# The inverse of a gated delta rule in 64x64 diagonal blocks, and a later start for four zero transfers

## The diff under test

The inverse works on the 64x64 diagonal blocks of each matrix: five levels instead of six, each product 64 rows by 64 columns, those of the upper block on rows and columns 0 to 63 of the array and those of the lower block on 64 to 127, in turn. A sixth step makes the block off the diagonal from the two inverses. The masks and the identity are copied into compact tiles first. The buffers of the inverse shrink to half, and its products go to other banks (U in 2 and 0, T in 4 and 6), so it first waits for the last projection's eviction. ScalarE evicts the transposed matrix in three pieces. The four transfers of zeros wait for w_ps = 2, the second group of products with the inverse, instead of the last projection's eviction. The last averaging steps of the pooling are split over levels 4 and 5.

```diff
@@ gpsimd
-            pl.wait_ge(s["evac"], N_PROJ1)
+            pl.wait_ge(s["w_ps"], 2)
             for part in range(4):
                 pl.dma_start(rows_[:, part * n_rows:(part + 1) * n_rows, :], m3(blank, n_rows)).then_inc(s["zeroed"], 16)
             pl.wait_ge(s["operand"], 8)
             pl.dma_start(kk[:, :, :], keys).then_inc(s["keys_in"], 16)
@@ helpers
+        UP, DN = slice(0, HB), slice(HB, P)
+        U_BANK, T_BANK = (2, 0), (4, 6)
+        def block_of(b0, base, i, rows):
+            return bank(b0 + i // 2, HB, base=base + i % 2 * HB)[rows, :]
...
@@ tensor
-            for l in range(1, 7):
+            IN_TURN = ((0, UP), (2, DN), (1, UP), (3, DN), (2, UP), (0, DN), (3, UP), (1, DN))
+            def on_blocks(b0, base, left, right, c):
+                for i, rows in IN_TURN:
+                    m = tm(block_of(b0, base, i, rows), left[rows, c * DH + i, :], right[rows, c * DH + i, :],
+                           start=True, stop=True)
+                return m
+            pe.wait_ge(s["evac"], N_PROJ1)
+            for l in range(1, 6):
                 for c in range(TB):
                     pe.wait_ge(s["amt"], 2 * l - 1 + c)
-                    for i in range(c * DH, (c + 1) * DH):
-                        m = tm(i4(2)[:, i, :], AmT[l % 2][:, i, :], Tm[:, i, :], start=True, stop=True)
-                    m.then_inc(s["U"], 1)
+                    on_blocks(U_BANK[c], 0, AmT[l % 2], Tm, c).then_inc(s["U"], 1)
                 for c in range(TB):
...
-                    if l < 6:
-                        for i in range(c * DH, (c + 1) * DH):
-                            m = tm(i4(4)[:, i, :], TT[:, i, :], Us[:, i, :], start=True, stop=True)
-                    for i in range(c * DH, (c + 1) * DH):
-                        m = tm(i4(6)[:, i, :], Us[:, i, :], TT[:, i, :], start=True, stop=True)
-                    m.then_inc(s["Tp"], 1)
+                    on_blocks(T_BANK[c], 0, TTc, Us, c)
+                    on_blocks(T_BANK[c], 2 * HB, Us, TTc, c).then_inc(s["Tp"], 1)
+            for c in range(TB):
+                pe.wait_ge(s["amt"], 11 + c)
+                for i in range(DH):
+                    m = tm(block_of(U_BANK[c], 0, i, DN), A21[UP, c * DH + i, :], Tm[UP, c * DH + i, :],
+                           start=True, stop=True)
+                m.then_inc(s["U"], 1)
+            for c in range(TB):
+                pe.wait_ge(s["U_sb"], 11 + c)
+                pe.wait_ge(s["tt_ok"], 11 + c)
+                for i in range(DH):
+                    m = tm(block_of(T_BANK[c], 0, i, UP), Us[DN, c * DH + i, :], TT[DN, c * DH + i, DN],
+                           start=True, stop=True)
+                m.then_inc(s["Tp"], 1)
@@ scalar
-                    A(AnT[:, :, :], i4(4), ACT.Copy).then_inc(s["AnT_sb"], 1)
+                    A(A21[UP, :, :], i4(4)[UP, :, DN], ACT.Copy)
+                    A(AnT[UP, :, :], i4(4)[UP, :, UP], ACT.Copy)
+                    A(AnT[DN, :, :], i4(4)[DN, :, DN], ACT.Copy).then_inc(s["AnT_sb"], 1)
...
-                    A(of(Us, c), of(i4(2), c), ACT.Copy).then_inc(s["U_sb"], 1)
+                    A(by_bank(Us, c, rows), by_bank_ps(U_BANK[c], 0, rows), ACT.Copy).then_inc(s["U_sb"], 1)
+            for c in range(TB):
+                act.wait_ge(s["Tp"], 11 + c)
+                A(by_bank(TT, c, UP, DN), by_bank_ps(T_BANK[c], 0, UP), ACT.Copy).then_inc(s["U_sb"], 1)
@@ vector
+                if n == 11:
+                    masks = cst[:, 2 * P:9 * P].rearrange("p (m n) -> p m n", n=P)
+                    for rows in (UP, DN):
+                        V.tensor_copy(msk[rows, :, :], masks[rows, :, rows])
+                        V.tensor_copy(idc[rows, :], ident[rows, rows])
+                    ch(V.memset(TT[DN, :, UP], 0.0))
...
-                        V.tensor_tensor(of(Tm, c), of(Tm, c), of(i4(4), c), ALU.add).then_inc(s["amt"], 1)
-                    V.tensor_tensor(of(TT, c), of(TT, c), of(i4(6), c), ALU.add).then_inc(s["tt_ok"], 1)
+                    V.tensor_tensor(by_bank(Tm, c), by_bank(Tm, c), by_bank_ps(T_BANK[c], 0), ALU.add)\
+                     .then_inc(s["amt"], 1)
                     if l < 5:
-                        ch(V.tensor_tensor(of(AmT[l % 2], c), of(AnT, c), m3(LMT[l + 2], DH), ALU.mult))
+                        V.tensor_tensor(by_bank(TTc, c), by_bank(TTc, c), by_bank_ps(T_BANK[c], 2 * HB), ALU.add)\
+                         .then_inc(s["tt_ok"], 1)
...
```

More of the change, by code:

```diff
@@ L38 @@
 MH, MD = 8, 64
+HB = 64
 RH = 4
@@ L202, in program @@
         b = [keep]
-        AmT2 = place("AmT2", [NI, P], at=b)
+        C8 = [NI, HB]
+        AmT2 = place("AmT2", C8, at=b)
         rn = place("rn", [DH, T], at=b)
@@ L211, in program @@
         gbc = place("gbc", I8, at=a)
-        AmT = [AmT2, gbc]
+        g_at = [a[0] - 4 * NI * P]
+        AmT = [AmT2, place("AmT1", C8, at=g_at)]
         Dm = place("Dm", I8, at=a)
-        Tm = Dm
         DT = place("DT", I8, at=a)
         X = place("X", I8, at=a)
-        Us = X
+        x_at = [a[0] - 4 * NI * P]
+        Us = place("Us", C8, at=x_at)
         attnT = DT
         An = place("An", I8, at=a)
-        AnT = place("AnT", I8, at=a)
+        AnT = place("AnT", C8, at=a)
+        A21 = place("A21", C8, at=a)
+        Tm = place("Tm", C8, at=a)
+        TTc = place("TTc", C8, at=a)
+        msk = place("msk", [7, HB], at=a)
+        idc = place("idc", [HB], at=a)
         TT = place("TT", I8, at=a)
@@ L576, in program, with blocks, by_bank, by_bank_ps @@
         i4 = lambda b0, n=NI: bank(b0, n * P).rearrange("p (i n) -> p i n", n=P)
+        UP, DN = slice(0, HB), slice(HB, P)
+        U_BANK, T_BANK = (2, 0), (4, 6)
+        def block_of(b0, base, i, rows):
+            return bank(b0 + i // 2, HB, base=base + i % 2 * HB)[rows, :]
+        def blocks(b0, base, rows=slice(0, P)):
+            return bank(b0, 1024).rearrange("p (b n) -> p b n", b=2)[rows, :, base:base + 2 * HB]
+        def by_bank(buf, c, rows=slice(0, P), cols=slice(0, HB)):
+            return buf[rows, c * DH:(c + 1) * DH, cols].rearrange("p (b i) n -> p b i n", b=2)
+        def by_bank_ps(b0, base, rows=slice(0, P)):
+            return blocks(b0, base, rows).rearrange("p b (i n) -> p b i n", n=HB)
+        def over(ap, n):
+            return ap.unsqueeze(1).to_broadcast([ap.shape[0], n, ap.shape[1]])
         @block.tensor
@@ L712, in _ @@
                         pe.wait_ge(s["kv_ready"], 1)
-                    if l < 6:
-                        for i in range(c * DH, (c + 1) * DH):
-                            m = tm(i4(4)[:, i, :], TT[:, i, :], Us[:, i, :], start=True, stop=True)
-                    for i in range(c * DH, (c + 1) * DH):
-                        m = tm(i4(6)[:, i, :], Us[:, i, :], TT[:, i, :], start=True, stop=True)
-                    m.then_inc(s["Tp"], 1)
-            pe.wait_ge(s["tt_ok"], 13)
+                    on_blocks(T_BANK[c], 0, TTc, Us, c)
[13 more added lines that the diff above has]
+                m.then_inc(s["Tp"], 1)
+            pe.wait_ge(s["U_sb"], 13)
             for i in range(DH):
@@ L723, in _ @@
             m.then_inc(s["w_ps"], 1)
-            pe.wait_ge(s["tt_ok"], 14)
+            pe.wait_ge(s["U_sb"], 14)
             for h in range(DH):
@@ L1219, in _ @@
                     act.wait_ge(s["AnT"], 1)
-                    A(AnT[:, :, :], i4(4), ACT.Copy).then_inc(s["AnT_sb"], 1)
+                    A(A21[UP, :, :], i4(4)[UP, :, DN], ACT.Copy)
+                    A(AnT[UP, :, :], i4(4)[UP, :, UP], ACT.Copy)
+                    A(AnT[DN, :, :], i4(4)[DN, :, DN], ACT.Copy).then_inc(s["AnT_sb"], 1)
             for l in range(1, 7):
+                rows = DN if l == 6 else slice(0, P)
                 for c in range(TB):
                     act.wait_ge(s["U"], 2 * l - 1 + c)
-                    A(of(Us, c), of(i4(2), c), ACT.Copy).then_inc(s["U_sb"], 1)
+                    A(by_bank(Us, c, rows), by_bank_ps(U_BANK[c], 0, rows), ACT.Copy).then_inc(s["U_sb"], 1)
+            for c in range(TB):
+                act.wait_ge(s["Tp"], 11 + c)
+                A(by_bank(TT, c, UP, DN), by_bank_ps(T_BANK[c], 0, UP), ACT.Copy).then_inc(s["U_sb"], 1)
             act.wait_ge(s["w_ps"], 1)
@@ L1657, in _ @@
                     dve.wait_ge(s["An_ready"], 1)
-                    ch(V.tensor_tensor(Tm[:, :, :], An[:, :, :], m3(LM0, NI), ALU.mult))
-                    V.tensor_tensor(Tm[:, :, :], Tm[:, :, :], m3(ident[:, :], NI), ALU.add)
+                    for rows in (UP, DN):
+                        m = V.tensor_tensor(Tm[rows, :, :], An[rows, :, rows], over(msk[rows, 0, :], NI), ALU.mult)
+                    ch(m)
+                    V.tensor_tensor(Tm[:, :, :], Tm[:, :, :], over(idc[:, :], NI), ALU.add)
                 if n == 16:
@@ L1665, in _ @@
                     dve.wait_ge(s["AnT_sb"], 1)
-                    V.tensor_tensor(AmT[1][:, :, :], AnT[:, :, :], m3(LMT[1], NI), ALU.mult).then_inc(s["amt"], 2)
```

(30 more changed lines are left out.)

## The computation

```python
# mixer, per head and chunk (the kernel uses chunks of 128 tokens: 2 chunks x 4 heads = 8 matrices)
a_mat = where(strict, (k_beta @ k.T) * decay, 0)           # strictly lower triangular
t_mat = triangular_solve(eye + a_mat, eye, lower=True)     # the inverse
w_vals = t_mat @ v_beta
k_cumdecay = t_mat @ (k_beta * exp(g))
...
x = x + concatenate([o, pool_out]) @ w_out
# expert layer: 8 heads pick 16 of 16,384 experts for each token, by keys
scores = (norm(x) @ w_query) against sub_keys; top 16; softmax -> gates
x = x + (gelu(norm(x) @ expert_down) * gates) @ expert_up
```

## Where the time went without the edit

| what | value |
|---|---|
| time, median of 3 | 1297.37 us |
| profiled execution, own time | 1298.07 us |
| its span | 1296.3 us |
| PE busy | 1278.9 us (99%) |
| DVE, ACT, POOL busy | 963.9, 760.7, 482.6 us |
| mean granted clock | 0.998 |
| DMA of the whole span | 253.00 MB, 195 GB/s |
| DMA in the fourth of 40 slices | 9 tenths or more busy, 386 GB/s |
| weight tiles | 412 of 512.0 KB, 4.1 us to landing |
| transfers of zeros | 4 of 4096.0 KB |
| keys | 1 of 1024.0 KB, 5.3 us to landing |

### Profiler output for the unedited kernel

The page is one execution under the profiler, slowest core; times in us unless marked ns, Lnnn a source line. Parts: engine busy times, 40 slices in busy tenths (PEclk is TensorE's granted clock), DMA queues, the critical chain, the costliest instruction groups (busy, mean ns, idle before and its releaser), DMA issues. The chain is left out here.

```text
span 1296.3 us, 25968 instructions
## 1 busy us (share of the span) xinstructions
PE 1278.9 (99%) x8501; PEld 1164.1 (90%) x8501; DVE 963.9 (74%) x1898; ACT 760.7 (59%) x1153; POOL 482.6 (37%) x276
## 2 busy tenths in 40 slices
PE   9999999999999999999999999999999999999997
PEld 8999799999999999998888888888889988888886
DVE  6886677999999458886666666667666768777775
ACT  6833556777777766664445555554465556555556
POOL 1010001888888888877876774000000000000000
PEclk9999999999999999999999999999999999999999
DMA  7459654767777776668888888777665345555551
GB/s 259 150 175 386 223 165 147 191 179 185 182 186 178 189 185 163 159 165 206 216 215 212 223 217 242 238 241 241 225 237 176 132 129 172 189 191 188 187 195 65
DMA packets 119324, 253.00 MB, mean 195 GB/s; under 512 B 44336, under 2 KB 60848, under 8 KB 118752
## 3 DMA queue, kind: packets, MB, share of 16 engines
q1 hardware_dynamic: 77232, 229.24, 54.5%
q0 software_dynamic: 42032, 22.99, 11.2%
HBM read 234.23 MB, written 17.96 MB: 195 GB/s over the span
## 5 line engine op out<-in xcount | busy, mean ns | idle before, releaser
L469 DVE TENSOR_TENSOR wlo<-raw,whi 128x1024 fp32r<-128x1024 f32 (+1 forms) x500 | 508.7, 1033 | 122.0 <-ACT whi L454 111.2
L454 ACT ACTIVATE whi<-raw 128x1024 fp32r<-128x1024 f32 x412 | 434.8, 1057 | 232.1 <-PE ps L476 216.6
L420 POOL DMA_INDIRECT gates_dense<-gate,spot x256 | 471.1, 1840 | 164.2 <-issue 78.1
L474 PE MATMUL ps<-parts,whi 128*128 128x256 f32 x1472 | 422.5, 287 | 2.1 <-DVE parts L562 2.0
L475 PE MATMUL ps<-parts,whi 128*128 128x256 f32 x1472 | 416.2, 283 | 0.0
L476 PE MATMUL ps<-parts,wlo 128*128 128x256 f32 x1472 | 416.2, 283 | 0.0
L474 PEld LDWEIGHTS ps<-parts,whi 128*128 128x128 f32 x1472 | 282.0, 192 | 4.7 <-issue 3.3
L475 PEld LDWEIGHTS ps<-parts,whi 128*128 128x128 f32 x1472 | 282.1, 192 | 0.0
L476 PEld LDWEIGHTS ps<-parts,wlo 128*128 128x128 f32 x1472 | 281.9, 192 | 0.0
L474 PE MATMUL ps<-whi,phi 128*128 128x512 f32 x600 | 234.1, 390 | 1.4 <-DVE plo L1905 0.7
L475 PE MATMUL ps<-wlo,phi 128*128 128x512 f32 x600 | 233.7, 389 | 0.0
(11 more groups left out here) (373 smaller groups left out, 1350.4 us busy)
## 6 DMA issues: line engine op xcount, KB each, us to landing
raw<-in_wts SPq DMA_DIRECT2D x412, 512.0 KB, 4.1
gates_dense<-pf POOLq DMA_DIRECT2D x4, 4096.0 KB, 30.8
gd<-gates_dense SPq DMA_DIRECT2D x22, 256.0 KB, 5.2
gd<-gates_dense SPq DMA_DIRECT2D x10, 512.0 KB, 6.0
gates_dense<-gate,spot POOLq DMA_INDIRECT x256
cst<-in_c POOLq DMA_DIRECT2D x1, 1216.0 KB, 6.6
xt<-in_x_tok SPq DMA_DIRECT2D x2, 512.0 KB, 4.5
kk<-in_keys POOLq DMA_DIRECT2D x1, 1024.0 KB, 5.3
```

What stands on the lines that cost most here:

```text
L420: pl.indirect_dma_start(out=dense, out_offset=bass.IndirectOffsetOnAxis(ap=spot[:, tb, h, k:k + 1], axis=0), in_=gate[:, tb, h, k:k + 1], ...
L454: nc.scalar.activation(whi[:, j, :], raw_tile(j // 2, j % 2), ACT.Copy).then_inc(s["w_hi"], 1)
L469: m = nc.vector.tensor_tensor(wlo[:, j, c], raw_tile(j // 2, j % 2)[:, c], whi[:, j, c].bitcast(F32), ALU.subtract)
L474: nc.tensor.matmul(out_ap, wh, xh, start=first, stop=False, skip_group_check=True)
```

## Measured

The edit cost 1.1% of the run time.

| | before | after |
|---|---|---|
| time, median | 1297.36 us (1297.18 to 1297.78, 4 runs) | 1312.15 us (1311.27 to 1312.74, 4 runs) |
| ratio, 95% interval | | 1.0113 (1.0098 to 1.0127) |
| profiled execution, its span | 1298.07, 1296.3 us | 1312.65, 1310.8 us |
| PE busy | 1278.9 us | 1268.4 us |
| mean granted clock | 0.998 | 0.989 |

TensorE does 10.5 us less and the kernel takes 14.8 us more. The timeline of TensorE after, columns as in the earlier trace rows: one level of the inverse to the next, the products behind it, and the first product of the query projection.

The account below looks back on a forecast made before the run. TensorE, busy 99% of the span, was taken to bound the kernel. Terms: 1297.4 - 12 (inverse) + 24 (wait for keys) + 1.5 (clock) = 1310.9 us; predicted 1311 us, range 1295 to 1320.

Parts of the forecast that it names:

- The inverse, "12 us less": Inverse in 64x64 blocks on both array halves: level 5.7 to 3.3 us, 5 levels save 12 us; net 12 us less.
- TensorE stands still for about 24 us.: Before the query stage: TensorE waits for keys queued behind the late zeros, landing 62 us after the zeros' start; +24 us.
- Its clock may fall in that gap; I add 1.5 us.: TensorE's clock may fall while it stands still for the keys before the query stage; +1.5 us.
- The keys' transfer is not held behind the zeros, and only the inverse's saving stays: 1286 us.: Strongest way to a faster kernel: keys not held or sharing engines early, only the inverse's saving stays, 1286 us; faster 0.20.

## Afterwards

### Why the prediction was right, and where a step of it missed

The kernel was predicted at 1311 us, in a range of 1295 to 1320, and took 1312.15.

**The main cause** of the longer time is the late start of the zeros together with the order of one DMA queue. The keys of the expert layer, 1,024 KB, are issued by GpSimd behind the four transfers of zeros, 16 MB. With the zeros started behind the inverse, the keys landed 46.5 us after their issue instead of 5.3, and TensorE stood still for them for 20.7 us. That the late zeros do it is shown by moving them alone, with the old inverse: it cost 25.7 us. That the order of the queue does it is shown twice: issuing the keys at nearly the same moment (128.3 against 126.6 us) on the weights' queue, with the zeros and the full DMA engines unchanged, let them land in 13.2 us and brought the kernel to 1296.84 us, 15.3 less; issuing them ahead of the zeros on the same queue let them land in 5.9 us, at 1296.29 us. Whoever looks only for free bandwidth misses this: with the keys on the weights' queue the engines were as full as in the changed kernel. The Trainium skill, "DMA: Bandwidth & Descriptors", section "Queues, rings and completion order", has each DMA engine take turns between the queues that have work for it, a packet at a time. By that rule keys on another queue need not wait for the zeros, and the trace agrees: they landed at 141.5 us, some 31 us before the last zeros of the same run, at 172.7.

**The inverse, "12 us less".** Right within half a microsecond: a level fell from 5.7 us to 3.4 to 3.5 (3.3 was forecast), and the first product with the inverse came 11.5 us earlier. The inverse itself is 13.2 us shorter and starts 1.7 us later, behind the last projection's eviction, where the forecast gave about 1 us back. That the two halves of the array overlap was read from two attention products of 64 rows that together took 0.3 us, where 0.44 were due one after the other. It holds: a group of eight 64x64 products takes 0.46 us in turn on the halves, and 0.58 with four on one half and then four on the other, where products of neighbouring groups still overlap.

**"TensorE stands still for about 24 us."** The mechanism was right, and so was its size. The keys were to land 62 us after the zeros' start, with 23 MB moved by then; they landed at 173.1, 61.8 us after it at 111.3, and 22.65 MB had been moved. But the term was filed whole under the keys: their wait took 20.7 us, and 3.0 us were lost earlier, in the output projection, where a tile of weights came late under the zeros. The prediction counted the weights only as bytes in front of the keys, not as something that TensorE waits for. In this kernel that changes nothing in the sum, since the keys' landing sets the end and an earlier wait only shortens theirs; with the keys freed it is what sets the time.

**"Its clock may fall in that gap; I add 1.5 us."** Right in kind, 0.5 us too small: the granted clock was 0.50 (1.2 GHz) from the end of the wait to 177 us, which costs 2.0 us. It had been low once before, behind the 3.0 us wait for weights, for 1.5 us that the wait for the keys took in.

**"The keys' transfer is not held behind the zeros, and only the inverse's saving stays: 1286 us."** This step, the way to the other side, fell. It took the inverse's saving and the place of the zeros for independent. With the keys freed the kernel took 1296.84 and 1296.29 us, and with the zeros back at their old place 1296.72 us. In each of them about 10 of the 11.5 us are lost again, each time to something that needs the DMA engines while the zeros fill them:
- zeros during the short inverse: two stops of 2.1 and 1.6 us in it for which the profile shows no wait, low clock behind the first, and 3.9 us of waiting for weights in the output projection, which now comes earlier relative to the zeros;
- zeros behind the inverse, keys on the weights' queue: 3.0 us for weights, and 4.6 for a copy of ScalarE, which was late because the last weight tiles ahead of it were;
- keys first, then zeros: 4.2 us for weights, 2.5 us for that copy, and among the 4.2 a wait that goes back to a table of 65 KB that had queued behind the zeros for 47.0 us.

Only with the zeros started early in the projection, so that they land by 100.8 us, did the kernel get faster: 1289.50 us, ratio 0.9936 (0.9920 to 0.9953). So the new inverse is worth 11.1 us beside late zeros (1323.25 against 1312.15) and about 1 us beside zeros at their old place (0.9991, 0.9981 to 1.0000, so 0 to 2.5 us). New inverse and zeros in the projection together are worth 7.9 us; how much of it is the inverse's is not shown, as the old inverse was not run with the zeros there.

**The stops in the inverse** come only while the zeros are in flight, and at fixed places in TensorE's program: after 164, 291 and 417 recorded products of 64x64 (two records for each product), that is some 127 products and as many weight loads apart, whatever the order of the products. The traces point at instructions that arrive late. The DMA queue of kind "instruction" that the profile calls q8 made 33 transfers in the kernel before, 16 KB each, about 250 recorded instructions of TensorE apart where its code has no loop. In the changed kernel, with no zeros during the inverse, TensorE passes the 164th record at 94.2 us, such a transfer starts 0.5 us later, and there is no stop. With the zeros back at their old place it passes it at 94.1 us, the transfer starts only at 98.6, TensorE stops at 98.8, 127 records further on, and goes on at 100.9. All five stops of three kernels end 1.3 to 1.5 us after the end of a transfer of this queue. The Trainium skill, "Runtime: NRT & Kernel Launch", section "Instruction fetch mechanics", says that the sequencer refills its instruction memory in blocks of 16 KiB, 256 instructions, through a DMA queue of its own, and calls the cost of a block's boundary mostly hidden. The distance between the stops, 126 products and 127 loads or 253 records, agrees with the block; that the cost is hidden holds in this case only while the zeros are not in flight. The old inverse ran through 48 records of products in 5.7 us, the new one through 96 in 3.4 to 3.5, so a block lasts only 4.4 us in it, and a transfer that is late by some 4 us is felt.

**What stays open** is how the zeros hold the transfer back: that it is asked for as TensorE passes the block's place, and then has to take its turn on the full engines, is argued from its coming at once without them and late beside them. No run changed the instructions' own traffic.

### What to carry to other kernels

A large fill that nobody waits for is not free by being off the critical path: list what is issued behind it on its queue, down to tables of 65 KB, and when each is needed, and give it a stretch in which nothing short of slack needs the DMA engines. A stage that has been made shorter also moves everything behind it closer to transfers that did not move; check which of them had only a few tenths of a microsecond to spare (here a weight tile, 0.35 us of waiting in the kernel before). Code that runs through its instructions faster needs them sooner, too, and they come over the same DMA engines. And time the two halves of a change apart: here the inverse was worth -11 us beside late zeros and -1 beside early ones, the late zeros +26 us beside the old inverse and +15 beside the new one (1312.15 against 1296.72), and neither number holds without saying where the other stood.

### What the runs showed of the hardware

- Two 64x64 fp32 products on different halves of the array overlap, also between groups: 0.46 us for eight in turn, 0.58 us for four and four, where four 128x128 products took 0.89 us.
- With the DMA engines at a share of 1.0, a load of 1,024 KB took 13.2 us on SyncE's queue among the weights, and 46.5 us on GpSimd's behind 16 MB. Once the zeros had landed it took 5.1 to 5.3 us, and 5.9 issued 0.5 us ahead of them.
- TensorE stopped for up to 2.4 us without any wait in the profile, at intervals of about 127 recorded products and 127 weight loads, only while a large fill was in flight, and went on 1.3 to 1.5 us after a 16 KB transfer of the instruction queue had ended.
- The granted clock was low behind several waits of TensorE: 0.69 over 140 to 145 us, behind a wait of 3.0 us, and 0.70 over 5.8 us behind a stop of 2.1 us. It was not so behind every wait: with the zeros in the projection it stayed at 1.00 behind a wait of 2.1 us at 66.7 us, and was 0.70 from 98.4 to 104 us behind a stop of 1.7 us.
